# Delta rule on one core: cumulated gates as one row per head, and a last small level of four tiles

### What does this kernel compute?

```python
gcum = jnp.cumsum(gc, axis=-1)
diff = gcum[..., :, None] - gcum[..., None, :]
decay = jnp.where(tril_incl, jnp.exp(jnp.where(tril_incl, diff, 0.0)), 0.0)
m = jnp.where(strict, jnp.einsum('bhid,bhjd->bhij', kb, kc) * decay, 0.0)
sol = lax.linalg.triangular_solve(eye + m, rhs, left_side=True, lower=True, unit_diagonal=True)
...
att = jnp.einsum('bhid,bhjd->bhij', qc, kc) * decay
```

### What was edited?

The gates of all heads are cumulated once, ahead of the bodies, by ten full-precision products that put them into PSUM as rows (heads as partitions, tokens as columns), twice: partitions 0 to 31 and 32 to 63. VectorE rounds them to the one-pass type in `gcr`, and replaces the second copy by what the rounding lost. In a body, a column of `pick` (ones in rows h and 32 + h) broadcast to 128 columns selects head h: two one-pass products per value head, 512 and 128 columns wide, add the row to the mask. At level 4, small products and VectorE operations leave the sample tile out, whose blocks are complete at 16 rows. To make room, `newh` and `hist` share one tensor and `d_wab` lies in `t64`, which is therefore cleared later.

```diff
+        gcr = sb("gcr", [P, TOK], F32R)
+        pick = sb("pick", [P, GDN_VH], F32R)
...
+        def blocks(lv):
+            return TT if 2 ** lv < SLEN else PT
...
+        def gc_bank(t, q):
+            return msc[q, 0, col(t)] if t < PT else msc[q, 1, P:2 * P]
...
             for t in range(TT):
+                for q in QUADS[0:2]:
+                    pe.matmul(gc_bank(t, q), gq[:, t * GDN_VH:t * GDN_VH + ROWS],
+                              const(C_L128 if t < PT else C_L16), start=True, stop=True, skip_group_check=True)
+            for t in range(TT):
...
                 if s == 0:
                     parts(0, 5)
+                    pe.wait_ge(gdn["gc"].sem, gdn["gc"].at(0))
...
-                    for t in range(TT):
-                        mm = pe.matmul(pair[v][:, col(t)], num("g", t, v).broadcast_to([P, P]),
-                                       const(C_L128 if t < PT else C_L16), start=False, stop=True,
+                    row = pick[0:2 * ROWS, 2 * s + v:2 * s + v + 1].broadcast_to([2 * ROWS, P])
+                    for n in (slice(0, SEQ), slice(SEQ, TOK)):
+                        mm = pe.matmul(pair[v][:, n], row, gcr[0:2 * ROWS, n], start=False, stop=True,
                                        skip_group_check=True)
...
                 def small_p(lv, v):
                     pe.wait_ge(gdn["t"].sem, gdn["t"].at(s, after(lv - 1, v)))
-                    for t in range(TT):
+                    for t in range(blocks(lv)):
...
                 def small_y(lv, v):
                     pe.wait_ge(gdn["p"].sem, gdn["p"].at(s, product(lv, v)))
-                    for t in range(TT):
+                    for t in range(blocks(lv)):
...
-            dve.memset(t64[:], 0.0)
...
             dve.tensor_copy(halves(d_ab), msc[:, 0:2, 0:HALF]).then_inc(gdn["ab"].sem, gdn["ab"].by)
+            dve.memset(t64[:], 0.0)
...
+            two, upper = slice(0, 2 * ROWS), slice(ROWS, 2 * ROWS)
+            dve.tensor_copy(gcr[two, 0:SEQ], msc[two, 0, :])
+            dve.tensor_copy(gcr[two, SEQ:TOK], gc_bank(PT, two)).then_inc(gdn["gc_hi"].sem, gdn["gc_hi"].by)
+            dve.wait_ge(gdn["gc_hi"].sem, gdn["gc_hi"].at(0))
+            dve.tensor_tensor(gcr[upper, 0:SEQ], msc[upper, 0, :], gcr[upper, 0:SEQ].bitcast(F32), ALU.subtract)
+            ins = dve.tensor_tensor(gcr[upper, SEQ:TOK], gc_bank(PT, upper), gcr[upper, SEQ:TOK].bitcast(F32),
+                                    ALU.subtract)
+            ins.then_inc(gdn["gc"].sem, gdn["gc"].by)
...
-                    dve.transpose(c_T[:, v].rearrange("p t n -> p (t n)"), c_U[:, v].rearrange("p t n -> p (t n)"))\
+                    n = blocks(lv)
+                    dve.transpose(c_T[:, v, 0:n].rearrange("p t n -> p (t n)"),
+                                  c_U[:, v, 0:n].rearrange("p t n -> p (t n)"))\
                        .then_inc(gdn["t"].sem, gdn["t"].by)
...
-                        ins = dve.tensor_tensor(c_P[:, v], bank5(v, 0), small_mask(lv), ALU.mult)
+                        n = blocks(lv)
+                        ins = dve.tensor_tensor(c_P[:, v, 0:n], bank5(v, 0, n), small_mask(lv), ALU.mult)
...
-                        ins = dve.tensor_tensor(c_U[:, v], c_U[:, v], bank5(v, 1), ALU.subtract)
+                        n = blocks(lv)
+                        ins = dve.tensor_tensor(c_U[:, v, 0:n], c_U[:, v, 0:n], bank5(v, 1, n), ALU.subtract)
...
+            dve.tensor_tensor(pick[0:2 * ROWS, :], ident[0:2 * ROWS, 0:GDN_VH], ident[0:2 * ROWS, ROWS:ROWS + GDN_VH],
+                              ALU.add)
```

More of the change, by code:

```diff
@@ L130, in build @@
         convw = sb("convw", [P, GDN_KH, 4 * CONV])
-        hist = sb("hist", [P, GDN_KH, 4 * STREAMS * HIST])
-        newh = sb("newh", [P, GDN_KH, 4 * (STREAMS + 1) * HIST])
+        conv_state = sb("conv_state", [P, GDN_KH * 4 * (STREAMS + 1) * HIST])
+        hist = conv_state[:, GDN_KH * 4 * HIST:].rearrange("p (h n) -> p h n", h=GDN_KH)
+        newh = conv_state[:].rearrange("p (h n) -> p h n", h=GDN_KH)
+        gcr = sb("gcr", [P, TOK], F32R)
+        pick = sb("pick", [P, GDN_VH], F32R)
         t64 = sb("t64", [P, 2, PT, 2 * ROWS])
@@ L1270, in build @@
         assert at2 <= 896
-        d_wab = newh[:].rearrange("p h n -> p (h n)")[:, GDN_KH * 108 - KT * 32:].rearrange(
+        d_wab = t64[:].rearrange("p v t n -> p (v t n)")[:, 0:KT * 32].rearrange(
             "p (k n) -> p k n", k=KT)
@@ L1281, in build @@
         gdn = {n: Signal("gdn_" + n, per=p) for n, p in dict(
-            ab_part=1, ab=1, ab_mm=1, gates=7, gact=5, cum_mm=1, cact=3, copied=1, zero=1, cum=1, neg=1, conv_h=1,
+            ab_part=1, ab=1, ab_mm=1, gates=7, gact=5, cum_mm=1, cact=3, copied=1, zero=1, cum=1, neg=1, gc_hi=1, gc=1, conv_h=1,
             hq=1, qk_mm=2, sq=NU, ss=1, std=1, rs=2, qt=1, kt=1, v_mm=2, v=2, kq_mm=2, kq=2, kk_mm=1, kk=2, qkm_mm=1,
@@ L1320, in after, with bank5 @@
             return 2 * lv + v
+        def blocks(lv):
+            return TT if 2 ** lv < SLEN else PT
         def product(lv, v):
             return 2 * (lv - 1) + v
-        def bank5(v, j, q=slice(0, P)):
-            return msc[q, 2 * v + j, 0:TT * ROWS].rearrange("p (t n) -> p t n", t=TT)
+        def gc_bank(t, q):
+            return msc[q, 0, col(t)] if t < PT else msc[q, 1, P:2 * P]
+        def bank5(v, j, n):
+            return msc[:, 2 * v + j, 0:n * ROWS].rearrange("p (t n) -> p t n", t=n)
         def bank4(v, j, q, at=0, n=ROWS):
@@ L1847, in small_mask @@
                     m = cs[q, C_MASK + lv * ROWS:C_MASK + (lv + 1) * ROWS]
-                    return m.unsqueeze(1).broadcast_to([m.shape[0], TT, ROWS])
+                    return m.unsqueeze(1).broadcast_to([m.shape[0], blocks(lv), ROWS])
                 def turned(lv, v):
                     dve.wait_ge(gdn["u"].sem, gdn["u"].at(s, after(lv, v)))
-                    dve.transpose(c_T[:, v].rearrange("p t n -> p (t n)"), c_U[:, v].rearrange("p t n -> p (t n)"))\
+                    n = blocks(lv)
+                    dve.transpose(c_T[:, v, 0:n].rearrange("p t n -> p (t n)"),
+                                  c_U[:, v, 0:n].rearrange("p t n -> p (t n)"))\
                        .then_inc(gdn["t"].sem, gdn["t"].by)
@@ L2032, in _ @@
             for dst, src in ((d_wab, w_ab), (d_adt, a_dt.broadcast_to([P, 2, GDN_VH])),
-                             (convw[:], conv_w), (hist[:], hist_in)):
+                             (convw[:], conv_w), (hist, hist_in)):
                 sp.dma_start(dst, src).then_inc(d_param.sem, d_param.by)
@@ L2041, in _ @@
             sp.wait_ge(conv_done.sem, conv_done.at(4 * GDN_KH - 1))
-            sp.dma_start(hist_out, newh[:]).then_inc(hist_stored.sem, hist_stored.by)
+            sp.dma_start(hist_out, newh).then_inc(hist_stored.sem, hist_stored.by)
             sp.wait_ge(y_stored.sem, y_stored.at(0, 2 * KT - 1))
```

### What did one profiled run look like?

One profiled execution on the slowest core, in us unless ns is written; L12 is line 12 of the kernel. 1 busy time (PEld: TensorE's weight loads), 2 busy tenths in 40 slices (PEclk: granted clock), 3 DMA queues, 4 the chain that ended last, 5 costly groups with the idle time before them and its releaser, 6 DMA issues.

```text
span 3132.2 us, 61217 instructions
## 1 busy us (share of the span) xinstructions
PE 3006.7 (96%) x25598; PEld 2873.4 (92%) x25598; DVE 1298.4 (41%) x2011; ACT 970.5 (31%) x1821; POOL 996.7 (32%) x452
## 2 busy tenths in 40 slices
PE   8999998999999999999999989999999979999998
PEld 8999997887899999999999988888988868999997
DVE  3222234334621213622222567777277756212135
ACT  2111126333411111411111355454355444111113
POOL 3333333221533333533333421111211105333332
PEclk9999999999999999999999999999999989999999
DMA  3222221222112222212222211211121112122222
GB/s 135 75 74 81 77 86 55 82 77 78 68 68 75 74 81 76 79 65 77 75 82 74 81 42 64 71 64 65 67 71 64 67 36 80 68 74 74 82 74 87
DMA packets 63472, 230.61 MB, mean 74 GB/s; under 512 B 8385, under 2 KB 12353, under 8 KB 59906
## 3 DMA queue, kind: packets, MB, share of 16 engines
q1 hardware_dynamic: 58050, 200.27, 18.3%
q10 hardware_dynamic: 5184, 26.74, 2.4%
HBM read 209.76 MB, written 17.22 MB: 72 GB/s over the span
## 4 chain that ended last, share of the span: by engine, by line
PE 81%; DVE 11%; issue 4%; ACT 3%; POOL 0%; DVEq 0%; ACTq 0%; POOLq 0%
PE gem L253 57%; PE gem L762 10%; PE gem L457 4%; DVE work L626 1%; PE msc L747 1%; PE msc L1440 1%; DVE work L1861 1%; DVE work L1763 1%; DVE msc L643 1%; DVE work L649 1%; PE msc L1432 1%; PE msc L971 1%; DVE work L1964 1%; PE msc L979 1%; PE msc L1527 1%
## 5 line engine op out<-in xcount | busy, mean ns | idle before, releaser
L309 POOL TENSOR_TENSOR wl<-raw,wh 128x1024 fp32r<-128x1024 f32 x312 | 783.0, 2510 | 1898.3 <-ACT wh L281 1876.1
L281 ACT CAST wh<-raw 128x1024 fp32r<-128x1024 f32 x302 | 317.1, 1050 | 1366.8 <-PE gem L253 1347.7
L253 PE MATMUL gem<-xh,wh 128*128 128x320 f32 x2592 | 590.6, 309 | 0.3 <-POOL wl L309 0.3
L253 PE MATMUL gem<-xh,wl 128*128 128x320 f32 x2592 | 590.7, 309 | 0.0
L253 PE MATMUL gem<-xl,wh 128*128 128x320 f32 x2592 | 590.4, 309 | 0.0
L253 PEld LDWEIGHTS gem<-xh,wh 128*128 128x128 f32 x2592 | 433.4, 188 | 0.5 <-issue 0.5
L253 PEld LDWEIGHTS gem<-xl,wh 128*128 128x128 f32 x2592 | 433.3, 188 | 0.0
L253 PEld LDWEIGHTS gem<-xh,wl 128*128 128x128 f32 x2592 | 433.1, 188 | 0.0
L378 DVE TENSOR_TENSOR work<-work,gem 128x640 f32<-128x640 f32 x88 | 72.3, 821 | 869.5 <-PE gem L253 846.7
L762 PE MATMUL gem<-xh,wh 128*128 128x320 f32 x1056 | 270.8, 338 | 9.4 <-DVE xh L2071 9.4
L253 PE MATMUL gem<-hh,wh 128*128 128x320 f32 x1216 | 277.1, 309 | 1.8 <-DVE hl L1210 1.8
(11 more groups left out here) (311 smaller groups left out, 4138.6 us busy)
## 6 DMA issues: line engine op xcount, KB each, us to landing
raw<-wstream SPq DMA_DIRECT2D x368, 512.0 KB, 3.5
work<-gdn_s ACTq DMA_DIRECT2D x8, 1024.0 KB, 4.9
gdn_s_out<-work ACTq DMA_DIRECT2D x8, 1024.0 KB, 5.5
work<-gla_s ACTq DMA_DIRECT2D x4, 1024.0 KB, 6.3
gla_s_out<-work ACTq DMA_DIRECT2D x4, 1024.0 KB, 3.9
x<-x_in SPq DMA_DIRECT2D x2, 1280.0 KB, 8.1
y_out<-x SPq DMA_DIRECT2D x16, 160.0 KB, 1.8
gdn_p_out<-work ACTq DMA_DIRECT2D x8, 128.0 KB, 5.9
```

The source lines that it names most:

```text
L253: mm = pe.matmul(gem[:, par, s, 0:HALF], w, r[:, k, s * HALF:(s + 1) * HALF], start=(k == 0 and n == 0), stop=(k == kts - 1 and n == 2))
L281: act.copy(wh[:, par, :], raw[:, par, :]).then_inc(hi_ready.sem, hi_ready.by)
L309: pool.tensor_tensor(wl[:, par, :], raw[:, par, :], wh[:, par, :].bitcast(F32), ALU.subtract)\
```

### How long did it take before?

| | before |
|---|---|
| median of three runs | 3135.43 us (3134.74 to 3136.14) |
| profiled execution | 3133.99 us, span 3132.2 us |
| TensorE busy over the span | 3006.7 us (96%) |
| VectorE, ScalarE, GpSimd busy | 1298.4, 970.5, 996.7 us |
| share of the chain that ended last | TensorE 81%, VectorE 11%, issue 4%, ScalarE 3% |
| L1419, all 80 products | 160 records, 275 ns median of one |
| ScalarE idle before L1668 until L1419 ended | 2.8 us in 8 times |
| TensorE waits, 1850 to 2560 us: L1432 for VectorE L1852 | 5.6 us in 5 times, longest 4.3 us |
| the same: L1440 for issue; L1432 for issue | 7.3 us in 8 times; 4.5 us in 6 times |
| granted clock, 1840 to 1850 us (gates set up, first body) | 0.83 |

### What did the forecast say?

In the bodies TensorE runs nearly without gaps but waits for VectorE at the triangular inverse. 2.8 + 2.0 - 2.2 gives 2.6 us gain; 2 us added makes near 4.6 us: 3130.8 us, range 3124.5 to 3136.

### Faster or slower?

The kernel now needs 0.81% more time.

The changed kernel takes 3166.58 us (median of four runs, 3163.09 to 3172.4), the kernel before 3135.78 us beside it. The ratio is 1.0081, 95% interval 1.0059 to 1.0102: slower by about 0.8%, outside the forecast range of 3124.5 to 3136 us.

A forecast was written before the change was run, and what follows sets the result against it.

The forecast's parts named there:

- the two new products of a head: Gates in each body: two one-pass products at 0.30 us replace five full-precision ones at 1.08 us, 0.78 us less per head.
- That step, 0.35 us a body: Exponentials behind the gates in each body: they then wait only for the table load, 0.35 us earlier, 2.8 us in all.
- The step that failed: First small product in each body: VectorE is the path from the exponentials; TensorE arrives 1.5 us earlier and waits longer.
- The rival named in the prediction: Gates' setup at half clock and longer waits lowering the bodies' clock: some 7 us lost, 3142 us; slower by over 0.2%: 0.04.
- The 2 us added for "issue" gaps: Behind the triangular inverse: longer waits may swallow unexplained issue gaps, 2 us added to the gain.
- Setup: Once: ten full-precision gate products at 0.22 us cost 2.2 us on TensorE; four new VectorE operations fit its idle time.
- Level 4: Last small level in each body: one tile of five dropped, about 0.25 us per body, 2 us gained.

### Why was the prediction wrong?

The forecast was 3130.8 us, a gain of 0.15%; the kernel became slower by about 0.8%.

The main cause: the gate rows moved the end of a projection tile on TensorE further forward than VectorE's own path, and that brought GpSimd's split of the next weights (the remainder after rounding) in front of VectorE's subtraction I - L of the second head (identity less the masked block, the operation from which the small products start). In seven of eight bodies the subtraction took 2.35 us in place of 0.33 us, the first small product waited 2.75 us in the body read (19.1 us in seven waits), and TensorE's granted clock fell at each of the seven waits: 0.94 in place of 1.00 from the first body's gate products to the eighth's, a stretch that grew from 653 to 689 us. With ScalarE's cast held back until that subtraction could go first, and nothing else undone, the kernel took 3136.47 us against 3137.55 us for the kernel before. With the split brought forward in the kernel before, all its products kept, that kernel went to 3157.05 us.

Point by point:

- **What moved whom.** From the first product that writes the mask (the first mask pass) to the projection behind the gates, TensorE took 2.83 us before (2119.86 to 2122.69 us) and 1.84 us after (2288.66 to 2290.50 us): 0.99 us freed. The forecast had 1.56 us: it put the two new products of a head at 0.30 us, the price of the two mask passes, and they took 0.48 us to the next group's start; the mask passes took about 0.1 us longer as well. VectorE's I - L of the second head came 8.17 us after that first mask pass before, 7.83 us after: 0.34 us earlier, because the exponentials start when ScalarE's table load ends. That step, 0.35 us a body, was right. ScalarE's emptying of the tile, which waits for TensorE, came 6.64 us after the first mask pass before and 5.66 us after: 0.98 us earlier, like TensorE. The difference, 0.65 us, is what turned the order round: the split had begun 0.31 us after I - L and now began 0.33 us before it.
- **The step that failed.** The prediction said that TensorE "will arrive 1.5 us earlier and wait longer", and took VectorE's time from the exponentials to the first small product, the path it priced, as fixed; on that path the one subtraction measured 2.02 us longer. TensorE's projection parts do more than fill its time. A finished tile lets ScalarE empty it and cast the next weights, and the cast starts GpSimd's split. The split was off the chain of work that ended last, so it had no place in the sum; its start was tied to TensorE all the same. The price could be read from the kernel before: in its eighth body a split started within the masking just ahead of I - L, one operation of VectorE took 2.37 us in place of 0.32 us, TensorE waited 4.29 us at its first small products (the 4.3 us in the table of that profile), and its granted clock was 0.51 from 2524 to 2531 us.
- **The rival named in the prediction** was a fall of the clock in the bodies and in the gates' setup, at 7 us. The fall in the bodies came, from a wait that the prediction had not seen, and dearer: TensorE was busy 20.4 us longer in the bodies, with fewer products. In the gates' setup it was less than before (granted clock 0.94 from 1835 us to the first body, 0.88 before).
- **How the loss divides.** In the stretch of the bodies TensorE is idle 15.6 us longer and busy 20.4 us longer in the profiled execution, although it has less to do. The idling is the new wait, less what other waits lost. The busy time goes with the lower clock (pairs of projection passes at 0.90 us in place of 0.56 us). The two do not come in a fixed proportion: with the gate rows alone (3157.65 us) the profiled execution had the same seven waits, 2.59 to 2.76 us, and TensorE idled 55.9 us in the bodies, but the clock fell at five of them only, its mean was 0.99, and TensorE was busy for 615.1 us against 614.6 us in the kernel before. The wait came in every profile with the meeting; how much the clock added varied.
- **The 2 us added for "issue" gaps.** The gaps shrank: ahead of small products in the bodies TensorE had 8.2 us of them in 11 times before and 2.0 us in 4 times after. But the waits for VectorE in the same places grew by 22 us, where the forecast let them take up freed time alone (0.99 us a body as measured).
- **Setup.** Ten products for the gates were put at 2.2 us; the next group starts 1.22 us after them (1840.07 to 1841.29 us). They write 32 partitions each, and the rows they were priced by write 128; why they were cheaper was not tested.
- **Level 4.** The forecast gave it 2 us. Left alone in the kernel before it measured 0.9995, interval 0.9985 to 1.0005, which holds both 2 us and nothing.
- **What stays open.** With the meeting taken away by holding the cast the kernel measured 1.0000, interval 0.9981 to 1.0019, and the forecast of 0.9985 lies inside it: neither shown nor refuted. In that profile TensorE's clock fell at other places in the bodies (mean 0.98), and whether that comes from the freed time or from the held cast was not isolated. Whether shorter level 4 makes the clock fall more once the meeting is there was not isolated: the gate rows alone came to 1.0074, the whole change to 1.0081, and the intervals overlap. Why the clock fell behind some waits of 2.7 us and not behind others is open too.

### What carries over to other kernels?

Before making an engine faster, list which engines start on its results, also those far from the critical path, and see in the timeline what their instructions will then run beside. A gap of 0.31 us between the starts of two instructions on engines that get in each other's way is a dependency that no semaphore shows; here it was worth holding the cast with a wait, which took back the whole loss. Look for the same meeting elsewhere in the trace of the kernel before: the longest wait of an engine there can be the price that the change will pay in other places. And freed time ahead of a wait is not merely neutral: count what a longer wait does to TensorE's clock from the granted clock of stretches behind such waits.

### What did the runs show of the hardware?

- A VectorE operation with two SBUF inputs that starts a third of a microsecond behind a GpSimd operation with two SBUF inputs is held until that is over: 0.33 us became 2.35 us beside a split of 2.50 us. One that started 0.31 us ahead of the split was not stretched, nor were, beside the split, a transpose with one input (0.35 us) and a product with one input in PSUM (0.33 us). The kernel before shows the same order elsewhere: a step of the convolution (L1763, two SBUF inputs) took 2.89 to 2.93 us in all eight places where it started within a split, and 0.91 us in all eight where a split started about 0.3 us behind it.
- One input is not enough to be safe: in the kernel before a rounding copy from SBUF to SBUF (L1208, 128x640) took 0.48 to 0.49 us in nine places without GpSimd and 1.57 to 2.71 us in the nine where it started within a GpSimd operation.
- TensorE's granted clock fell to its lower level behind a wait of 2.75 us between small 32x32 products (0.50 from 2301 to 2304 us); a pair of projection passes 2.8 us behind the end of the wait took 0.90 us, behind a wait of 0.73 us at the same place 0.56 us. It fell at all seven waits of 2.59 to 2.76 us with the whole change and at all seven of 2.11 to 2.12 us with the split brought forward, at five of seven of 2.59 to 2.76 us with the gate rows alone, and behind none of the seven of 0.54 to 0.74 us with the cast held back.
- One-pass products on 64 rows and 512 and 128 columns took 0.48 us to the next group's start for the first head and 0.49 us for the second; the mask passes of the same columns on 128 rows ahead of them took 0.38 and 0.49 us. In the kernel before those mask passes took 0.30 and 0.37 us.
